# The bias sum of a final layer norm, split by columns between VectorE and GpSimd

**Profiler page.** How to read it: one execution, slowest core, us unless ns; L and a number is a source line. 1 busy time by engine, 2 the same in 40 slices (tenths; PEclk the granted TensorE clock), 3 DMA queues, 4 the chain that set the end, 5 groups by cost and what they waited for, 6 DMA issues and landing times. The chain is left out here.

```text
span 2583.6 us, 26060 instructions
## 1 busy us (share of the span) xinstructions
PE 2400.5 (93%) x9806; PEld 1400.2 (54%) x9806; DVE 1293.3 (50%) x2672; ACT 572.1 (22%) x1310; POOL 627.3 (24%) x528
## 2 busy tenths in 40 slices
PE   8899899989999999999999999999999999599992
PEld 5577556654444444444444666644554644487771
DVE  4344414443467777877645466665501446411115
ACT  3344423321122222222212111111100211011111
POOL 1000000044443454444162000006241043012212
PEclk9999999999999999999999999999999999699996
DMA  4000110112110111011244000003250222558875
GB/s 163 1 1 1 49 66 1 49 63 79 33 33 17 33 33 32 18 33 33 74 123 126 33 5 33 33 1 137 92 195 0 66 81 102 198 161 263 259 225 179
DMA packets 144628, 201.77 MB, mean 78 GB/s; under 512 B 16753, under 2 KB 101617, under 8 KB 144497
## 3 DMA queue, kind: packets, MB, share of 16 engines
q1 hardware_dynamic: 137584, 174.87, 20.5%
q0 software_dynamic: 6912, 25.17, 4.1%
HBM read 162.27 MB, written 37.75 MB: 77 GB/s over the span
## 5 line engine op out<-in xcount | busy, mean ns | idle before, releaser
L170 PE MATMUL banks<-arena 128*128 128x512 f32 (+15 forms) x8158 | 2230.4, 462 | 71.7 <-ACT arena L1050 8.9
L170 PEld LDWEIGHTS banks<-arena 128*128 128x128 f32 (+4 forms) x8158 | 1221.3, 185 | 986.8 <-issue 855.7
L173 PE MATMUL banks<-arena 128*128 128x128 f32 (+2 forms) x1552 | 226.9, 284 | 60.8 <-DVE arena L445 10.3
L173 PEld LDWEIGHTS banks<-arena 128*128 128x128 f32 (+2 forms) x1552 | 183.2, 145 | 132.3 <-issue 80.0
L2081 POOL TENSOR_TENSOR arena<-arena 128x512 f32<-128x512 f32 (+3 forms) x160 | 154.4, 967 | 189.1 <-ACT arena L1895 169.5
L258 POOL TENSOR_TENSOR arena<-arena 128x1 f32<-128x1 f32 (+1 forms) x88 | 56.7, 646 | 521.5 <-DVE arena L2589 323.3
L1367 POOL TENSOR_TENSOR arena<-arena 128x512 f32<-128x512 f32 x15 | 25.3, 1684 | 603.2 <-DVE arena L1102 477.7
L1895 ACT ACTIVATE arena<-arena 128x512 f32<-128x512 f32 (+4 forms) x160 | 81.6, 576 | 325.4 <-DVE arena L1983 324.2
L1954 DVE TENSOR_TENSOR arena<-arena 128x512 f32<-128x512 f32 (+3 forms) x160 | 117.8, 800 | 28.4 <-ACT arena L1887 28.4
L1983 DVE TENSOR_TENSOR arena<-arena,banks 128x512 f32<-128x512 f32 (+4 forms) x160 | 89.7, 628 | 8.2 <-PE banks L173 8.2
L3375 POOL DMA_INDIRECT x_scratch<-arena,places x24 | 37.8, 1577 | 213.4 <-DVE arena L3526 213.4
(11 more groups left out here) (343 smaller groups left out, 1737.0 us busy)
## 6 DMA issues: line engine op xcount, KB each, us to landing
x_scratch<-arena SPq DMA_DIRECT2D x40, 512.0 KB, 2.9
arena<-in_o_w_in_dram SPq DMA_DIRECT2D x32, 512.0 KB, 5.5
arena<-x_scratch SPq DMA_DIRECT2D x32, 512.0 KB, 5.5
arena<-in_w_gate_dram SPq DMA_DIRECT2D x16, 1024.0 KB, 15.2
arena<-in_w_up_dram SPq DMA_DIRECT2D x16, 1024.0 KB, 17.4
arena<-in_w_down_dram SPq DMA_DIRECT2D x16, 1024.0 KB, 8.0
arena<-in_x_dram SPq DMA_DIRECT2D x16, 512.0 KB, 4.5
arena<-in_w_in_dram SPq DMA_DIRECT2D x16, 512.0 KB, 7.2
```

The costliest lines, as they stand in the source:

```text
L170: return pe.matmul(o, a, b, start=start, stop=stop)
L173: return pe.transpose(o, a, ident)
```

**Old kernel.**

| what | value |
|---|---|
| median of three runs | 2579.3 us |
| profiled execution: its own time | 2584.97 us |
| profiled execution: span | 2583.6 us |
| TensorE busy | 2400.5 us (93%) |
| VectorE busy | 1293.3 us (50%) |
| GpSimd busy | 627.3 us (24%) |
| ScalarE busy | 572.1 us (22%) |
| the first load of the final norm is issued | at 2542.56 us |
| the first statistics of the final norm start | at 2545.89 us |
| the last bias sum starts | at 2579.69 us, for 1.23 us |

**Task.**

```python
def layer_norm(x, g, b):
    xf = x.astype(jnp.float32)
    mu = xf.mean(-1, keepdims=True)
    var = jnp.square(xf - mu).mean(-1, keepdims=True)
    return ((xf - mu) * lax.rsqrt(var + LN_EPS) * g + b).astype(x.dtype)
...
        ff = grouped_moe(x, router_w, router_bias, w_gate[l], w_up[l], w_down[l])
        x = layer_norm(DEEPNORM_ALPHA * x + ff, ln_moe_g[l], ln_moe_b[l])
    return x
```

**Modification.** The bias sum of a tile is cut into columns 0 to 511, which stay on VectorE, and columns 512 to 1023, which GpSimd adds. GpSimd waits for the gain of the tile (`last_gain`) and does its half behind the root of the next tile. The store of a tile waits for both halves. The count `last_half` takes further values of a semaphore that an earlier stage used.

```diff
@@ sp_last
             for t in range(NT):
                 Y.wait_ge(xn_done, fin.xn + t + 1)
+                Y.wait_ge(last_half, t + 1)
                 sync.dma_start(out[0][128 * t:128 * t + 128, :], OTf[t]).then_inc(d_out.sem, 16)
@@ pool_last
                 root(s[:, 15:16], s[:, 14:15]).then_inc(pow_done.sem, 1)
+                if t:
+                    pool_last_half(t - 1)
+            pool_last_half(NT - 1)
+
+        last_half = lat_root.again(NT)
+
+        def pool_last_half(t):
+            G.wait_ge(d_g, g_moe + 32)
+            G.wait_ge(last_gain, t + 1)
+            pool.tensor_tensor(OTf[t][:, 512:1024], OTf[t][:, 512:1024], XB[1][:, 512:1024], ADD).then_inc(last_half.sem, 1)
@@ dve_last_out
             vec.tensor_tensor(OTf[t], OTf[t], XB[0], MUL).then_inc(last_gain.sem, 1)
             V.wait_ge(last_gain, t + 1)
-            vec.tensor_tensor(OTf[t], OTf[t], XB[1], ADD).then_inc(xn_done.sem, 1)
+            vec.tensor_tensor(OTf[t][:, 0:512], OTf[t][:, 0:512], XB[1][:, 0:512], ADD).then_inc(xn_done.sem, 1)
```

**Effect.** New time over old: 1.0028, so close to no change.

The changed kernel took 2587.34 us (median of 11 runs, 2584.14 to 2589.62), the kernel before, on the same chip, 2579.93 us (median of 11 runs, 2574.45 to 2582.89). The ratio is 1.0028, with a 95% interval of 1.0019 to 1.0037: slower by 0.28%, about 7 us, with 4.9 us at the interval's low end. The direction is clear in both; whether the time grew by more than 0.2% (5.2 us) is not, as 0.2% lies within both intervals.

The account below looks back on a forecast made before the run. The prediction took VectorE alone to bound the last 35 us. Seven tiles at +3.5 us and the last tile's +0.6 us gave +4.1 us, 2583.4 us; it predicted 2583.0 us, range 2575.3 to 2586.5.

Parts of the forecast that it names:

- the stretch: The last 35 us, the final norm: VectorE alone sets the pace; the split takes about 0.54 us from each tile's VectorE work.
- the turn: Each final-norm tile: GpSimd's half, up some 0.3 us before VectorE's half ends, goes next, ahead of the small step.
- The rival: Final norm: one-element step slips ahead of GpSimd's turn, seven tiles save 0.54 us each, 2576.1 us; faster by over 0.2%: 0.07.
- The price of the turn: Each of seven final-norm tiles: the small two-operand step waits about 0.95 us, ending 0.5 us later than now; +3.5 us altogether.
- the rival for a slower time: Final norm: GpSimd's turn costs the small step 1.1 us or slightly more, about 2585 us; slower by over 0.2%: 0.18.
- The last tile: End of the final norm: the two halves run one after the other, 0.69 + 1.1 - 1.23, about +0.6 us.
- The sum: Whole final norm: +3.5 us from seven tiles and +0.6 us from the last tile make +4.1 us, 2583.4 us.

**Why the prediction was wrong, point by point.**

The main cause of the slowdown: on each tile, GpSimd's half of the bias sum held up VectorE's next instruction with two tensor operands, the 128x1 shift, which took 1.22 us where it had taken 0.15. That is 1.07 us lost to win 0.54 us, so the time from gain to gain rose from 4.09 to 4.62 us. With the shift rewritten to read one tensor operand, and nothing else changed, it took 0.21 us, the time per tile was 3.61 us, and the ratio of the kernel to the one before fell from 1.0019 to 0.9995 on the same chip.

- **What bounds the stretch.** The prediction named VectorE as the pace of the final norm and saw the bias sum fall from 1.23 to 0.69 us. Both are so in the trace.
- **Who waits for whom.** It said that GpSimd's half would be up some 0.3 us before VectorE's half ends, and take its turn before the shift. The trace has 0.35 us (start at 2572.85, end of VectorE's half at 2573.20) and the turn as said. The rival, a shift that slips ahead, did not happen by itself; it did when GpSimd's half was made to wait for VectorE's half, and then the kernel gained: ratio 0.999 (0.9981 to 0.9999).
- **The price of the turn: the term that was mis-sized.** It set 0.95 us for the wait of the shift, read from a VectorE operation at 549 us that took 0.95 us longer behind a GpSimd add. It was 1.07 us (1.22 for 0.15), as the shift had to wait for all of what GpSimd's half still needed after VectorE's half: 1.12 us (2573.20 to 2574.32). A wait of 1.1 us stood in the prediction as the rival for a slower time, and that is the wait that came. The prediction then added whole durations, 1.25 + 0.69 + 0.95 + 0.15 = 3.04 us, and took from it a recorded 2.54 us, in which the shift begins 0.09 us before the bias sum ends. Like with like, its own terms give 0.95 - 0.54 = 0.41 us a tile, not 0.50, and +3.5 us for the sum, not +4.1. The trace has 1.07 - 0.54 = 0.53 us, so seven tiles cost 3.7 us and not 3.5. That its 3.04 us came close to the measured 3.08 (2574.34 - 2571.26) was luck: a wait that was too short and an overlap left out nearly made up for each other.
- **The last tile.** It set +0.6 us, as the two halves run one after the other; 3.07 against 2.49 us gives +0.58.
- **The sum.** +4.1 us was forecast, 39.31 - 35.03 = +4.28 us stands in the trace of the final norm, and 39.32 us is the same stretch in a second trace of the changed kernel. The 3.7 us of seven tiles and the 0.58 us of the last make up the 4.28.
- **The step that failed: the range and the chances laid round that sum.** The forecast was 2583.0 us with 2586.5 as the upper end and 0.75 for a change within 0.2%. The median was 2587.34 us, the ratio 1.0028 (1.0019 to 1.0037). Of the 4.3 us between forecast and median, 0.4 us come from a forecast below its own sum of 2583.4, 0.6 us from its starting point (2579.3 us from three runs, where eleven gave 2579.93), and 0.2 us from the sum (4.1 for 4.28). The remaining 3.1 us, 7.4 us between the medians less 4.3 in the final norm, are not in the final norm of the traces, and their cause is open. A second comparison of the same two kernels gave 1.0019 (1.0007 to 1.0032) and a median of 2586.35 us, just inside the range and within 0.2%, so on which side of these two bounds the time came out was in part luck. The room was too small for that: a sum of 4.1 us lies only 1.1 us below the bound of 5.2 us, and the prediction noted a spread of 5 us in three runs. Yet it gave the other side of the bound 0.18, and only 3.5 us of room above its time. Over 35 runs the kernel before spread by 14 us (2573.08 to 2587.07). Such a sum should have had a far higher chance of "slower" than 0.18.

On the mechanism, the Trainium skill, "SBUF — State Buffer", section "Who interferes with whom", says that a VectorE instruction with two inputs in SBUF contends with a GpSimd instruction that reads SBUF, and that "Issue order, not op shape, decides who blocks." The traces agree: GpSimd's half started at 2572.85 us, the shift at 2573.12, and the shift waited, though it has one element per partition; with GpSimd's half started behind it, it took 0.15 us. The same section says that a VectorE instruction with at most one SBUF input, outside the two-port modes, does not contend; the statistics, which are of this kind, took 1.27 to 1.28 us beside GpSimd's half. The rewritten shift took 0.21 us beside it. It reads one tensor from SBUF and the inverse root as a scalar of each partition, which lies in SBUF too, so in these traces such a scalar did not count as a second tensor.

**What to carry to other kernels.**

Work moved from VectorE to GpSimd is not free of VectorE: look at what VectorE does in the very time in which the GpSimd instruction runs, and count every instruction there that reads two tensors from SBUF and starts behind GpSimd's, however small, as waiting for GpSimd's end. Let GpSimd start behind the last of these and run beside work with one tensor operand; here that was a matter of one wait, and worth the difference between 4.62 and 3.56 us a tile. When the sum of a prediction lies about a microsecond from a bound and the runs spread by several, the far side of the bound needs a large chance too.

**What the runs showed of the hardware that was not expected.**

- Two VectorE instructions back to back don't keep GpSimd out. The shift is recorded as starting 0.08 us before VectorE's half of the bias sum ends (2573.12 against 2573.20), and still it ended only after GpSimd's half (2574.34 against 2574.32), which had started before it. The prediction had this order, but not the overlap in the records.
- A GpSimd add of 128x512 takes 1.27 us beside VectorE's statistics. Beside VectorE's half of the sum it took 1.47 us, of which 1.12 us were after the end of VectorE's half: so by this difference, an estimate, about 0.15 us of its time ran before its turn.
- The one-element scalar_tensor_tensor took 0.15 us and the tensor_scalar that does the same 0.21 us, which over the final norm without the split made 35.43 us for 35.03.
